# Attention heads in pairs on halves of the TensorE array, spread over the input projection and the output projection

## The edit

Two heads go together, so there are eight pairs, four of chunk attention and four of the other kind. The scores of a chunk pair stand alternately on rows 0 to 63 and 64 to 127 of the array. The outputs of every pair stand alternately on columns 0 to 63 and 64 to 127, in three matmuls a head, where there were two. The scale, the maximum and the copies take a pair in one instruction. The copies of the probabilities move from ScalarE to VectorE. Five of eight normalisations move from VectorE to GpSimd, whose rotation of the queries is split in two. The first pair starts after the first half of the last full w_in column group, and parts of w_out (a part is one of a tile's four chunks) stand between the steps of the later pairs. The order of the w_out tiles and the PSUM banks change with that; the weight tiles and their loads stay, but for the order of the w_out tiles.

```diff
--- before.py
+++ after.py
...
@@ -64,9 +64,13 @@
 GATHER_BANKS = (7, 3)
 RAW, HI, LO = 6, 3, 3
 LEAD = 3
-HEAD_STEPS = 2 * HEADS
-TURNS = HEADS // 2 + HEADS
-W_OUT_ORDER = [(0, 1), (0, 0), (1, 0), (1, 1)]
+PAIRS = HEADS
+CA_PAIRS = HEADS // 2
+DVE_NORMS = (2, 3, 7)
+POOL_NORMS = (0, 1, 4, 5, 6)
+W_OUT_ORDER = [(0, 1), (1, 1), (0, 0), (1, 0)]
+W_OUT_BANKS = (6, 2)
+LATENT_BANKS = (4, 5, 1)
 SCORES = P + SEQ
 NORMS = 5
 PERIOD = 3 * P
...
-        s_sb = sb("s_sb", [P, 3, SCORES])
+        s_sb = sb("s_sb", [P, 4, SCORES])
         pT = sb("pT", [P, 2, SCORES])
-        rot = sb("rot", [P, 4, P])
-        neg_max = sb("neg_max", [P, 3, TB])
-        p_sum = sb("p_sum", [P, 3, TB])
-        p_inv = sb("p_inv", [P, 3, TB])
+        neg_max = sb("neg_max", [P, 3, 2, TB])
+        p_sum = sb("p_sum", [P, 3, 2, TB])
+        p_inv = sb("p_inv", [P, 3, 2, TB])
...
+        s_pair = [s_sb[:, 0:2, :], s_sb[:, 2:4, :], z[:, :, 0:SCORES]]
...
+        def first_head(s):
+            return 2 * (s % CA_PAIRS)
+        def output_banks():
+            return ps[:, 4:6, SCORES:512]
+        blocks_of_row = ((0, P), (P, SCORES))
...
+            def normalise(layer, s):
+                i = PAIRS * layer + s
+                pool.wait_ge(p_inverted, i + 1)
+                for head in range(2):
+                    for b, (a, c) in enumerate(blocks_of_row):
+                        p = s_pair[i % 3][:, head, a:c]
+                        ins = nc.gpsimd.tensor_scalar(p, p, p_inv[:, i % 3, head, b:b + 1], None, ALU.mult)
+                ins.then_inc(p_ready_pool, 1)
+            def heads(layer):
+                normalise(layer, 0)
+                rotate_queries(layer, 0)
+                normalise(layer, 1)
+                rotate_queries(layer, 1)
+                for s in (4, 5, 6):
+                    normalise(layer, s)
...
+                def exponentials(s):
+                    i = P0 + s
+                    act.wait_ge(max_done, i + 1)
+                    for head in range(2):
+                        for b, (a, c) in enumerate(blocks_of_row):
+                            p = s_pair[i % 3][:, head, a:c]
+                            ins = nc.scalar.activation(p, p, ACT.Exp, bias=neg_max[:, i % 3, head, b:b + 1],
+                                                       accum_out=p_sum[:, i % 3, head, b:b + 1])
+                    ins.then_inc(exp_done, 1)
...
+                def scaled(s):
+                    i = P0 + s
+                    h = first_head(s)
+                    dve.wait_ge(sc_done, i + 1)
+                    if i >= 3:
+                        dve.wait_ge(pT_done, i - 2)
+                    if i % 3 == 2:
+                        dve.wait_ge(lt_done, 3 * (layer + 1))
+                    ca = s < CA_PAIRS
+                    added = bias[:, h:h + 2, :] if ca else bass.AP(mask.tensor, mask.offset, [mask.ap[0], [0, 2], [1, SCORES]])
+                    nc.vector.scalar_tensor_tensor(s_pair[i % 3], ps[:, 2:4, 0:SCORES], (HD if ca else QK_MLA) ** -0.5,
+                                                   added, ALU.mult, ALU.add).then_inc(sc_out, 1)
+                    dve.wait_ge(sc_out, i + 1)
+                    for b, (a, c) in enumerate(blocks_of_row):
+                        ins = nc.vector.tensor_reduce(neg_max[:, i % 3, :, b], s_pair[i % 3][:, :, a:c], AX.X, ALU.max, negate=True)
+                    ins.then_inc(max_done, 1)
+                def inverted(s):
+                    i = P0 + s
+                    dve.wait_ge(exp_done, i + 1)
+                    nc.vector.reciprocal(p_inv[:, i % 3, :, :], p_sum[:, i % 3, :, :]).then_inc(p_inverted, 1)
+                    if s in DVE_NORMS:
+                        dve.wait_ge(p_inverted, i + 1)
+                        for b, (a, c) in enumerate(blocks_of_row):
+                            p = s_pair[i % 3][:, :, a:c]
+                            inv = p_inv[:, i % 3, :, b:b + 1].to_broadcast([P, 2, c - a])
+                            ins = nc.vector.tensor_tensor(p, p, inv, ALU.mult)
+                        ins.then_inc(p_ready_dve, 1)
+                def probabilities_out(s):
+                    i = P0 + s
+                    dve.wait_ge(pT_done, i + 1)
+                    if i:
+                        dve.wait_ge(o_done, i)
+                    nc.vector.tensor_copy(pT[:, :, :], ps[:, 4:6, 0:SCORES]).then_inc(pT_out, 1)
...
+                def transpose_qk(s):
+                    i = P0 + s
+                    if s == 1:
+                        pe.wait_ge(lt_lo, 3 * (layer + 1))
+                    if s in (2, 3):
+                        pe.wait_ge(qk_out, i - 1)
+                        pe.wait_ge(z_out, 10 * layer + 8)
+                    if s >= CA_PAIRS:
+                        half = int(s >= CA_PAIRS + 2)
+                        pe.wait_ge(q_roped, 2 * (2 * layer + half + 1))
+                        pe.wait_ge(k_roped, 2 * (layer + 1))
+                        pe.wait_ge(kv_out, 2 * layer + half + 1)
+                        pe.wait_ge(qk_out, i)
+                    for head in range(1 if s < CA_PAIRS else 2):
+                        h = first_head(s) + head
+                        at, d = (i % 2, P) if s < CA_PAIRS else (head, QK_MLA)
                         for b in range(TB):
...
+                            if s < CA_PAIRS:
                                 q, k = z[:, b, CA_Q + h * HD:CA_Q + h * HD + P], z[:, b, CA_K + h * HD:CA_K + h * HD + P]
                             else:
                                 q, k = q_mla[:, b, h * d:(h + 1) * d], k_mla[:, b, h, :]
...
+                            nc.tensor.transpose(ps[0:d, at, b * P:(b + 1) * P], q, ident)
+                            last = nc.tensor.transpose(ps[0:d, at, SEQ + b * P:SEQ + (b + 1) * P], k, ident)
+                    last.then_inc(qk_done, 1)
+                def scores(s):
+                    i = P0 + s
+                    pe.wait_ge(qk_out, i + 1)
+                    if i:
+                        pe.wait_ge(sc_out, i)
+                    if s < CA_PAIRS:
+                        qk = [qkT[HD * head:HD * (head + 1), i % 2, :] for head in range(2)]
+                    else:
+                        qk = [qkT[0:QK_MLA, head, :] for head in range(2)]
+                    for head in range(2):
+                        nc.tensor.matmul(ps[:, 2 + head, 0:P], qk[head][:, 0:P], qk[head][:, SEQ:SEQ + P], start=True, stop=True)
+                    for head in range(2):
+                        ins = nc.tensor.matmul(ps[:, 2 + head, P:SCORES], qk[head][:, P:SEQ], qk[head][:, SEQ:2 * SEQ], start=True, stop=True)
+                    ins.then_inc(sc_done, 1)
+                def outputs(s):
+                    i = P0 + s
+                    pe.wait_ge(pT_out, i + 1)
+                    if s == 0:
+                        pe.wait_ge(z_out, 10 * (layer + 1))
+                    if s == CA_PAIRS:
+                        pe.wait_ge(kv_out, 2 * (layer + 1))
+                    values = z[:, :, CA_V:CA_V + CA] if s < CA_PAIRS else v_mla[:, :, :]
+                    v = [values[:, :, HD * (first_head(s) + head):HD * (first_head(s) + head + 1)] for head in range(2)]
+                    o = [output_banks()[HD * head:HD * (head + 1)] for head in range(2)]
+                    for b, block, start, stop in ((0, 0, True, True), (1, 0, True, False), (1, 1, False, True)):
+                        for head in range(2):
+                            at = P * (b + block)
+                            ins = nc.tensor.matmul(o[head][:, b, :], v[head][:, block, :], pT[:, head, at:at + P], start=start, stop=stop)
+                    ins.then_inc(o_done, 1)
+                def transpose_probabilities(s):
+                    i = P0 + s
+                    if s in DVE_NORMS:
+                        pe.wait_ge(p_ready_dve, len(DVE_NORMS) * layer + DVE_NORMS.index(s) + 1)
+                    else:
+                        pe.wait_ge(p_ready_pool, len(POOL_NORMS) * layer + POOL_NORMS.index(s) + 1)
+                    if i:
+                        pe.wait_ge(o_lo, i)
+                    if s == 0:
+                        pe.wait_ge(z_out, 10 * (layer + 1))
+                    for head in range(2):
                         for c in range(3):
...
+                            last = nc.tensor.transpose(ps[:, 4 + head, c * P:(c + 1) * P], s_pair[i % 3][:, head, c * P:(c + 1) * P], ident)
+                    last.then_inc(pT_done, 1)
+                def w_out(tile, part):
+                    g, half = W_OUT_ORDER[tile]
+                    n = n0 + 2 * N_IN + 4 + tile
+                    chunk = CA_PAIRS * (1 - half) + part
+                    if part == 0:
+                        tile_ready(n)
+                        if tile == 0:
+                            pe.wait_ge(kv_out, 2 * (layer + 1))
+                        if tile == 1:
+                            pe.wait_ge(sc_out, PAIRS * (layer + 1))
+                    pe.wait_ge(o_lo, P0 + chunk + 1)
```

(237 more changed lines are left out.)

292 lines of the change are left out of this document (82 added, 210 removed).

## What the kernel has to compute

```python
for i in range(DEPTH):
    h = rms_norm(x, attn_norm[i])
    c_q, c_kv, k_r, q_b, k_b, v_b = jnp.split(h @ w_in[i], split_points, axis=-1)   # 384,256,32,512,512,512
    a = mla_attention(c_q, c_kv, k_r, q_norm[i], w_uq[i], kv_norm[i], w_ukv[i])
    b = chunk_attention(q_b, k_b, v_b, rel_bias[i])
    x = x + jnp.concatenate([a, b], axis=-1) @ w_out[i]
    h = rms_norm(x, ffn_norm[i])
    f = swiglu(h, ...) if i % 2 == 0 else moe_swiglu(h, ...)
    x = x + f
return rms_norm(x, final_norm)

# mla_attention, 8 heads: q = rms_norm(c_q) @ w_uq (64 columns + 32 rotated ones a head),
#   k, v = rms_norm(c_kv) @ w_ukv, and 32 rotated columns of k shared by all heads
#   p = softmax(where(k_chunk <= q_chunk, (q_nope k_nope + q_rope k_rope) * scale, -1e30)); out = p @ v
# chunk_attention, 8 heads of 64 columns:
#   p = softmax(where(valid, q k * 64 ** -0.5 + rel_bias, -1e30)); out = p @ v
```

## Baseline

| what | value |
|---|---|
| median of three runs | 1507.74 us (1500.02 to 1508.04) |
| the profiled execution | 1499.76 us, span 1498.0 us |
| TensorE (PE) busy | 1457.8 us (97%) |
| VectorE (DVE) busy | 1141.6 us (76%) |
| ScalarE (ACT) busy | 987.7 us (66%) |
| GpSimd (POOL) busy | 71.0 us (5%) |
| chain of work that ended last, by engine | PE 95%, DVE 2%, issue 1%, ACT 1%, DMA 1% |
| layer 0, 68 to 150 us | PE 80.34 of 82.00 us busy, 16 DMA engines 33% |
| layer 1, 440 to 500 us | PE 58.66 of 60.00 us busy, granted clock 0.94, DMA 17% |
| the rest from 600 us on | PE 884.89 of 898.00 us busy, DMA 100% |

### Its profile

The page is one execution under the profiler, slowest core; times in us unless marked ns, Lnnn a source line. Parts: engine busy times, 40 slices in busy tenths (PEclk is TensorE's granted clock), DMA queues, the critical chain, the costliest instruction groups (busy, mean ns, idle before and its releaser), DMA issues.

```text
span 1498.0 us, 18951 instructions
## 1 busy us (share of the span) xinstructions
PE 1457.8 (97%) x6784; PEld 1199.9 (80%) x6784; DVE 1141.6 (76%) x887; ACT 987.7 (66%) x886; POOL 71.0 (5%) x92
## 2 busy tenths in 40 slices
PE   6999999999999899999999999999999999999996
PEld 5877788887886787888888888888888888888885
DVE  3576545445657669889888888888888888888996
ACT  4576434434557557777777777777777777777775
POOL 2010200000010001000000000000000000001020
PEclk9999999999999889999999999999999999999998
DMA  9723985555450459999999999999999999999992
GB/s 279 281 85 126 367 261 196 182 183 196 148 197 30 143 202 374 400 392 393 381 378 393 377 368 397 385 359 394 388 376 377 396 368 374 392 374 370 394 399 113
DMA packets 192628, 456.32 MB, mean 305 GB/s; under 512 B 7584, under 2 KB 11328, under 8 KB 192576
## 3 DMA queue, kind: packets, MB, share of 16 engines
q1 hardware_dynamic: 185344, 429.91, 78.9%
q0 software_dynamic: 7232, 25.74, 5.0%
HBM read 440.03 MB, written 15.60 MB: 304 GB/s over the span
## 4 chain that ended last, share of the span: by engine, by line
PE 95%; DVE 2%; issue 1%; ACT 1%; DMA 1%; SPq 0%; DVEq 0%; ACTq 0%
PE ps L315 29%; PE ps L317 29%; PE ps L316 29%; PE ps L1596 2%; PE ps L1418 1%; PE ps L1429 1%; PE ps L1406 1%; DMA raw<-in_w_in 1%; DVE w_lo L306 1%; PE ps L1405 1%; PE ps L1419 0%; PE ps L1548 0%; PE ps L1494 0%; PE ps L1557 0%; ACT w_hi L299 0%
## 5 line engine op out<-in xcount | busy, mean ns | idle before, releaser
L306 DVE TENSOR_TENSOR w_lo<-raw,w_hi 128x2048 fp32r<-128x2048 f32 x410 | 931.0, 2279 | 268.5 <-ACT w_hi L299 267.7
L299 ACT ACTIVATE w_hi<-raw 128x2048 fp32r<-128x2048 f32 x410 | 782.3, 1908 | 422.7 <-PE ps L317 408.0
L315 PE MATMUL ps<-w_hi,xT_hi 128*128 128x512 f32 (+1 forms) x1344 | 524.7, 390 | 6.1 <-DVE w_lo L306 6.1
L317 PE MATMUL ps<-w_hi,xT_lo 128*128 128x512 f32 (+1 forms) x1344 | 520.4, 387 | 0.0
L316 PE MATMUL ps<-w_lo,xT_hi 128*128 128x512 f32 (+1 forms) x1344 | 520.0, 387 | 0.0
L315 PEld LDWEIGHTS ps<-w_hi,xT_hi 128*128 128x128 f32 x1344 | 252.8, 188 | 57.8 <-issue 5.1
L317 PEld LDWEIGHTS ps<-w_hi,xT_lo 128*128 128x128 f32 x1344 | 252.7, 188 | 51.9
L316 PEld LDWEIGHTS ps<-w_lo,xT_hi 128*128 128x128 f32 x1344 | 253.0, 188 | 49.9
L315 PE MATMUL ps<-w_hi,uT_hi 128*128 128x512 f32 (+1 forms) x600 | 233.8, 390 | 2.2 <-DVE uT_lo L1061 1.6
L317 PE MATMUL ps<-w_hi,uT_lo 128*128 128x512 f32 (+1 forms) x600 | 232.4, 387 | 0.0
L316 PE MATMUL ps<-w_lo,uT_hi 128*128 128x512 f32 (+1 forms) x600 | 232.2, 387 | 0.0
(11 more groups left out here) (177 smaller groups left out, 664.2 us busy)
## 6 DMA issues: line engine op xcount, KB each, us to landing
raw<-in_moe_w SPq DMA_DIRECT2D x336, 1024.0 KB, 7.8
raw<-in_dense_w SPq DMA_DIRECT2D x42, 1024.0 KB, 5.0
raw<-in_w_in SPq DMA_DIRECT2D x16, 1024.0 KB, 9.1
raw<-in_w_out SPq DMA_DIRECT2D x8, 1024.0 KB, 5.2
rows_dram<-v_mla POOLq DMA_DIRECT2D x8, 1024.0 KB, 16.8
k_mla<-rows_dram POOLq DMA_DIRECT2D x7, 512.0 KB, 6.6
rows_dram<-v_mla POOLq DMA_DIRECT2D x7, 512.0 KB, 6.9
raw<-in_w_uq SPq DMA_DIRECT2D x4, 576.0 KB, 6.6
```

The source lines that it names most:

```text
L299: nc.scalar.activation(w_hi[:, n % HI, 0:w], raw[:, n % RAW, 0:w], ACT.Copy).then_inc(hi_ready, 1)
L306: nc.vector.tensor_tensor(w_lo[:, n % LO, 0:w], raw[:, n % RAW, 0:w], w_hi[:, n % HI, 0:w].bitcast(F32), ALU.subtract).then_inc(lo_ready, 1)
L315: nc.tensor.matmul(out_ap, x_hi, y_hi, start=start, stop=False)
L317: return nc.tensor.matmul(out_ap, x_lo, y_hi, start=False, stop=stop)
```

## Measured

Change in run time: -1.2%.

The changed kernel took 1482.58 us, the median of four runs (1481.98 to 1483.03). The kernel before took 1504.36 us beside it (four runs, 1500.02 to 1508.04). The ratio is 0.9883 with a 95% interval of 0.9852 to 0.9915, so the change makes the kernel 0.9% to 1.5% faster. The kernel before scatters by 0.5% between its runs and the changed one by 0.07%. Experiments are therefore compared with the 1482.58 us of the changed kernel, and stages by the two profiled executions, whose spans are 1498.0 and 1481.2 us, 16.8 us apart.

A forecast was written before the change was run, and what follows sets the result against it. TensorE was taken as the bound; 18.6 us from the halves, 2.7 us of filled waits and 2.5 us of clock made about 24 us, with new and removed waits equal, giving 1484 us, range 1467 to 1502.

The forecast's parts named there:

- TensorE bounds these stages, and time saved there reaches the end: Attention stages: TensorE is the bound there and nearly everywhere else, so time saved reaches the end; later weight loads start earlier.
- The outputs on column halves save 12.6 us in two layers: Attention outputs: two heads at once on 64 columns each save 6.3 us a layer over 16 heads.
- The scores of chunk heads on row halves save 6.0 us: Chunk attention scores: two heads at once on 64 rows each save 3.0 us a layer over 8 heads.
- The sum of the two, 18.6 us: Outputs and chunk scores on halves: 9.3 us a layer, an upper bound since the halves need not overlap wholly.
- The wait of 1.34 us where the heads begin is filled, and the clock of layer 1 stays up: Start of the heads: projection work fills TensorE's wait in both layers (2.7 us) and keeps layer 1's clock up (2.5 us or more).
- New waits and removed small waits cancel: Steps of a pair: new waits may cost a few microseconds, more even filling removes small waits; the two taken as equal.
- the sum of 24 us: Whole kernel: savings from the halves, filled waits and the clock in layer 1 together, about 24 us.
- The rival that the halves do not overlap: Attention pairs: no overlap, plus waits at the steps, about 1523 us; chance 0.06 for slower by over 0.5%.
- Its other half: Each of 16 pair steps waits about 1.3 us for GpSimd or VectorE, adding some 20 us less 5 of filled waits.

## Afterwards

### Why the prediction was right, and which term was off

The main cause of the gain is that two heads run on the two halves of the array at the same time, while work put between their steps hides the longer chain of a pair. The first part shows in two runs. With another matmul, one that spans both column halves, between the two heads' outputs the kernel took 1495.47 us, 12.9 us more than the changed kernel's 1482.58 us. With a matmul of the whole array between the two heads' scores it took 1489.51 us, 6.9 us more. Together this is 19.8 us, against 16.8 us between the spans of the two profiled executions. The second part is its condition. With six of the w_out parts put behind the heads again the kernel took 1505.63 us, 23.0 us more, and with the start of the heads put behind the input projection 1488.74 us, 6.2 us more. These figures overlap and aren't to be added up. What the copies moved to VectorE and the normalisations moved to GpSimd are worth by themselves was not tested.

The page of the Trainium skill "TensorEngine Tiling (Array Packing)", section Key Properties, says that different tiles of the array can load weights and multiply in parallel. The trace agrees: the outputs of two heads took 0.81 us, those of one alone 0.80 us.

Point by point:

- TensorE bounds these stages, and time saved there reaches the end. Right: the two stretches with attention in them lost 6.9 and 12.1 us, 2.6 us came back behind the second, and the span fell by 16.8 us.
- The outputs on column halves save 12.6 us in two layers. Right: keeping them apart cost 12.9 us, though small gaps and 3.0 us of absent waits, which about cancel, are in that figure.
- The scores of chunk heads on row halves save 6.0 us. Right in kind and a little small: keeping them apart cost 6.9 us. The forecast took the pace of 0.75 us from a head on 96 rows; a chunk head takes 0.85 us. The sum of the two, 18.6 us, was called an upper bound; the runs give 19.8 us, as the halves overlapped wholly and a chunk head takes longer than was forecast.
- The wait of 1.34 us where the heads begin is filled, and the clock of layer 1 stays up. Right in what came out: that wait is gone, and the granted clock is 1.00 from 415 to 495 us. In the kernel before it was 0.50 from 455 to 460 us and 0.83 in the next 5 us; by an estimate from these windows that cost 3.3 us (5 x 0.50 + 5 x 0.17), a little more than the 2.5 us of the forecast. That this wait brings the slow clock on is not shown: in layer 0 of the kernel before a wait of 1.34 us left the clock at 1.00, and in the changed kernel so did 1.33 us of idle time from 475 to 480 us.
- New waits and removed small waits cancel. This step failed. There were no small waits in the pace of a step to remove: from 68 to 150 us the kernel before has only the wait of 1.34 us and one of 0.3 us on TensorE, and a head's outputs take 0.79 us there and 0.80 us kept apart. New waits there were. In layer 0, TensorE waits 1.31 us for the low part of a pair's output, as a weight split of 2.56 us and a normalisation of 1.03 us stand ahead of it on VectorE (read from the trace, not tested by a run), and 0.19 and 0.18 us at two other steps. At the end of the attention stage it waits 1.49 us in layer 0 and 2.83 us in layer 1 for the last update of x, behind another split. Layer 1 has the 1.3 us wait as well. These are some 7 us: 2 x 1.7 in the heads and 4.3 at the two ends, less 0.8 for a smaller wait for the transposed x in layer 1 (0.99 us, where it was 1.78 us). With the split at the end moved behind the update the kernel took 1480.36 us, 2.2 us less, so that split accounts for about half of the waits at the ends.

That the forecast of 1484 us lies so close to 1482.58 us is partly luck: the sum of 24 us was taken from 1507.74 us, near the upper end of the scatter of the kernel before (median 1501.19 us in 18 later runs). Against the spans of the profiled executions, which differ by 16.8 us, the sum was 7 us too large, and that is about the size of the new waits. With the sizes that the runs show (19.8 us for the halves, 2.7 us for the waits filled in both layers, 3.3 us for the clock, 7 us for the new waits) the sum is some 19 us, so about 2 us stay open. Smaller terms beside them, such as the 0.3 us that a weight matmul takes in place of 0.23 us after each change from a head's step, were not tested alone.

The rival that the halves do not overlap is refuted by the two runs that kept the heads apart. Its other half, that each step would wait for VectorE or GpSimd, came true only with the w_out parts put behind the heads: waits of 1.05 to 2.63 us at each step of three pairs, and a clock of 0.50 for 15 us.

### What to carry to other kernels

Matmuls that use only half of the rows or columns of the array are worth trying in pairs on its two halves where TensorE is the bound. Pairing makes each step's chain longer (the copy of the probabilities took 0.96 us for a pair, on VectorE, and 0.49 us for a head before, on ScalarE), so work that doesn't depend on it has to stand between the steps. When the order of one engine is rewritten, look at what the others have queued ahead of the result that it waits for: here moving one weight split of 2.28 us on VectorE behind the last update of x gave 2.2 us, and another stands ahead of a wait of 1.3 us in each layer.

### What the runs showed of the hardware

Matmuls on different row halves overlapped even where the program put one head's matmuls wholly before the other's (0.86 us for the scores of a pair in turn, 0.85 us alternated). On column halves this was so only in part (1.08 us for the outputs of a pair in turn, 0.81 us alternated). To measure what the overlap is worth, a matmul that spans both halves had to stand between the heads: then each head took 0.80 to 0.86 us by itself.

GpSimd's normalisation of a pair, four instructions, took 2.99 us while VectorE was idle for most of that time and 2.98 us (at 104.15 and 109.10 us) while VectorE scaled scores, took maxima and copied. It took 5.02 us behind a weight split. GpSimd's timeline of the changed kernel, and then VectorE's with that split and a later one:

```profile
71.03 2.99 POOL L524 TENSOR_SCALAR s_sb<-s_sb,p_inv 128x128 f32<-128x128 f32 x4 [33.97 <-DVE p_inv L1026]
...
82.54 5.02 POOL L524 TENSOR_SCALAR s_sb<-s_sb,p_inv 128x128 f32<-128x128 f32 x4
```

```profile
82.42 2.28 DVE L314 TENSOR_TENSOR w_lo<-raw,w_hi 128x2048 fp32r<-128x2048 f32 x1
...
115.45 2.56 DVE L314 TENSOR_TENSOR w_lo<-raw,w_hi 128x2048 fp32r<-128x2048 f32 x1
```

The second normalisation began 0.12 us after a weight split of 2.28 us and took 2.03 us longer. The Trainium skill's page "SBUF — State Buffer", section "SBUF: two separate sides", says that a VectorE instruction with two inputs in SBUF and a GpSimd instruction that reads SBUF lock each other out of a shared port for a whole instruction. The trace fits this: the extra 2.03 us are nearly the 2.16 us that were left of the split. The other way round it fits only in part: the later split began 0.86 us before the end of a normalisation of 2.98 us and took only 0.28 us longer. No run tested this alone. The slow normalisation cost no time here: TensorE shows no wait for it.
